# The last pair of rows of the first expert stage summed on TensorE, and the last pair's up matrices sent in halves

### Which function is being tuned?

```python
def reference(...):
    x = first_block(...)     # ... ends in moe (32 experts, top 2, width 512), then a final RMSNorm with final_norm_g
    return second_block(x, ...)

def second_block(x, ...):
    h = _rmsnorm(x, norm_mix_g[l])
    z = h @ w_in[l]
    q, k, v, f, u_ssm, g_attn, g_ssm = jnp.split(z, splits, axis=-1)
    ...
    x = x + mixed @ w_out[l]
    x = x + _hier_moe(_rmsnorm(x, norm_ffn_g[l]), ...)

# the expert layer of the second block; the first block's has the same form
    for e in range(N_EXPERTS_2):
        h = jax.nn.silu(xt @ w_gate[e]) * (xt @ w_up[e])
        y = y + combine[:, e:e + 1] * (h @ w_down[e])
```

### What was edited?

In stage one GpSimd no longer adds the last pair's rows in DRAM. VectorE makes a table of zeros and ones during pair 8 (`token_hot`), and at the entry TensorE multiplies it with the last pair's rows in SBUF and adds the rows read back from DRAM through the identity, in all 16 products of 512 columns; the entry's squares and gains read the sums from PSUM, a tile's square ahead of its gain. The read of the rows waits for 15 adds. The `u` weight is sent ahead of that read, into a place that is free once pair 13's down product is done, and the table load moves behind the last down product. In both stages the last pair's two up matrices are sent as first halves and then second halves, and TensorE starts when the first halves are there. The overflow loops of all engines are skipped as a whole when there is no block.

```diff
-YADDED = (16 * (NP // 2), 16 * (NP // 2))
+YADDED = {6: (16 * (NP // 2), 16 * (NP // 2 - 1)), 9: (16 * (NP // 2), 16 * (NP // 2))}
...
-                if nm == "u":
-                    sp.dma_start(tabs, Km).then_inc(S("tab_in"), 16)
...
+            if m == 6:
+                L(dve.memset(work[:, 3 * D:4 * D], 0.0))
...
-        OVER_UNITS = {unit: 3 * NE + at for at, unit in enumerate("abd")}
-        PLACE_ORDER = ([("ring", i) for i in (0, 1, 4, 5, 2, 3)] + [("more", 0)] + [("kept", i) for i in (2, 0, 1)],
+        OVER_UNITS = {unit: 3 * NE + 1 + at for at, unit in enumerate("abd")}
+        PLACE_ORDER = ([("ring", i) for i in (0, 1, 4, 5, 3, 2)] + [("more", 0)] + [("kept", i) for i in (2, 0, 1)],
...
+        token_hot = work[:, 10240:10752].rearrange("p (u s) -> p u s", s=SLOT)
+        last_token = work[:, 10752:10753]
+
+        def token_hot_dve(m):
+            dve = nc.vector
+            dve.wait_ge(S(f"rowtok{m}"), since(f"rowtok{m}") + 1)
+            link("dve", dve, dve.tensor_copy(last_token, rowtok[:, NP - 1:NP]))
+            for u in range(SEQ // SLOT):
+                dve.tensor_scalar(token_hot[:, u, :], row("iota_slot")[:, SLOT:P], float(SLOT * (u - 1)), last_token,
+                                  ALU.add, ALU.is_equal).then_inc(S("token_hot"), 1)
...
+                if p == NP - 1:
+                    pe.wait_ge(S(f"part{m}_up"), since(f"part{m}_up") + 32)
+                    linears = [unit_view(ff, UNIT_AT["b", e]) for e in (2 * p, 2 * p + 1)]
+                else:
+                    linears = landed_pair("b", p)
                 first_half = pair_up(1, xT, linears, ff, 0, KD // 2)
                 if p == 0 and m == 6:
                     first_half.then_inc(S("halfway6"), 1)
+                if p == NP - 1:
+                    landed_pair("b", p)
                 pair_up(1, xT, linears, ff, KD // 2, KD).then_inc(S(f"up{m}"), 1)
...
+                if p == 8 and m == 6:
+                    token_hot_dve(m)
...
-            for q in range(NP):
+            for q in range(NP - (m == 6)):
...
-            tail = len(UNITS) - 4
+            tail = len(UNITS) - 6
             for at in refills:
                 if at < tail:
                     unit_eaten(sp, m, at - n_places(ff))
                     load(at)
 
+            for at in (tail, tail + 1):
+                unit_eaten(sp, m, at - n_places(ff))
+            for half in range(2):
+                for at in (tail, tail + 1):
+                    kind, e = UNITS[at]
+                    cut = slice(KD * ff // 2 * half, KD * ff // 2 * half + KD * ff // 2)
+                    sp.dma_start(unit_view(ff, at)[:, cut], unit_source(ff, kind, wa, wb, wc, expert(e))[:, cut]).then_inc(
+                        S(unit_signal(m, ff, at) if half else f"part{m}_up"), 16)
+
             def load_rows(at, c0, c1, signal):
                 kind, e = UNITS[at]
                 sp.dma_start(by_rows(unit_view(ff, at))[:, c0:c1, :],
                              by_rows(unit_source(ff, kind, wa, wb, wc, expert(e)))[:, c0:c1, :]).then_inc(S(signal), 16)
 
             nc_ = ff // P
-            for pair, cuts, first in ((tail, (0, nc_ // 2, nc_), 0), (tail + 2, range(nc_ + 1), 1)):
+            for pair, cuts, first in ((tail + 2, (0, nc_ // 2, nc_), 0), (tail + 4, range(nc_ + 1), 1)):
...
-            with pe.Fori(0, OVER_MAX) as b:
-                with pe.If(b < blocks):
...
+            with pe.If(blocks > 0):
+                with pe.Fori(0, OVER_MAX) as b:
+                    with pe.If(b < blocks):
...
+        summed = lambda t: ps[:, 2 * t:2 * t + 2, :].rearrange("p a n -> p (a n)")
+
+        def add_last_pair(t):
+            for hf in range(2):
+                nc.tensor.matmul(ps[:, 2 * t + hf, :], token_hot[:, 2 * t:2 * t + 2, :].rearrange("p u s -> p (u s)"),
+                                 yb[:, 1, 512 * hf:512 * hf + 512], start=True, stop=False)
+
+        def add_rows_back(pe, t):
+            pe.wait_ge(S(f"xback_{t}"), since(f"xback_{t}") + 16 * T)
+            for hf in range(2):
+                last = nc.tensor.matmul(ps[:, 2 * t + hf, :], ident[:, :], xn[:, t, 512 * hf:512 * hf + 512], start=False,
+                                        stop=True)
+            last.then_inc(S("n7_summed"), 1)
+
         def entry_pe(pe):
-            keep_busy(4, 3)
+            pe.wait_ge(S("token_hot"), since("token_hot") + SEQ // SLOT)
+            pe.wait_ge(S("yready6"), since("yready6") + NE)
+            add_last_pair(0)
+            add_last_pair(1)
+            add_rows_back(pe, 0)
+            add_rows_back(pe, 1)
+            for t in (2, 3):
+                add_last_pair(t)
+                add_rows_back(pe, t)
             for t in range(T):
                 pe.wait_ge(S("n7_xn"), since("n7_xn") + t + 1)
                 pe.wait_ge(S("n7_xa"), since("n7_xa") + t + 1)
@@ -2489,28 +2547,32 @@
                     last = nc.tensor.transpose(ps[:, 2 * t + k // 4, (k % 4) * P:(k % 4) * P + P],
                                                xn[:, t, k * P:k * P + P], ident[:, :])
                 last.then_inc(S("n7_turned"), 1)
-                if t == 0:
-                    keep_busy(4, 1)
+
+        SQUARES = ((0, 0), (0, 1), (1, 0), (0, 2), (1, 1), (0, 3), (1, 2), (1, 3))
...
+            def square(kind, t):
+                i = SQUARES.index((kind, t))
                 if i >= 2:
                     act.wait_ge(S("n7_sumsq"), since("n7_sumsq") + i - 1)
-                nc.scalar.activation(junk[:, :] if i % 2 else junk2[:, 0:D], src, ACT.Square,
-                                     accum_out=st[:, 4 * (i % 2) + t:4 * (i % 2) + t + 1]).then_inc(S("n7_sumsq"), 1)
+                nc.scalar.activation(junk[:, :] if i % 2 else junk2[:, 0:D], summed(t) if kind == 0 else x[:, t, :],
+                                     ACT.Square, accum_out=st[:, 4 * kind + t:4 * kind + t + 1]).then_inc(
+                    S("n7_sumsq"), 1)
 
             def scale(t):
                 act.wait_ge(S("n7_rstd"), since("n7_rstd") + t + 1)
                 nc.scalar.activation(xn[:, t, 512:D], x[:, t, 512:D], ACT.Identity, scale=qn(t)).then_inc(S("n7_xa"), 1)
 
-            for t in range(T):
-                act.wait_ge(S(f"xback_{t}"), since(f"xback_{t}") + 16)
-                square(t, xn[:, t, :], 2 * t)
-                act.wait_ge(S("n7_added"), since("n7_added") + t + 1)
-                square(t, x[:, t, :], 2 * t + 1)
-                if t:
-                    scale(t - 1)
+            for kind, t in SQUARES:
+                if kind == 0:
+                    act.wait_ge(S("n7_summed"), since("n7_summed") + t + 1)
+                    square(0, t)
+                else:
+                    act.wait_ge(S("n7_added"), since("n7_added") + t + 1)
+                    square(1, t)
+                    if t:
+                        scale(t - 1)
             scale(3)
...
             def gained(t):
-                dve.wait_ge(S(f"xback_{t}"), since(f"xback_{t}") + 16)
-                dve.tensor_tensor(x[:, t, :], xn[:, t, :], final_g, ALU.mult).then_inc(S("n7_added"), 1)
...
+                dve.wait_ge(S("n7_sumsq"), since("n7_sumsq") + SQUARES.index((0, t)) + 1)
...
+            unit_eaten(sp, 6, len(UNITS) - PLACES1)
+            load_part(sp, True, 0, 1)
             rows_added(sp, 6, over_sp(sp, 6, a["w1"], a["w3"], a["w2"], FF1))
             for t in range(T):
                 sp.dma_start(xn[:, t, :], hres[t * P:t * P + P, :]).then_inc(S(f"xback_{t}"), 16)
+            sp.wait_ge(S("ysum6"), since("ysum6") + NE)
+            sp.dma_start(tabs, Km).then_inc(S("tab_in"), 16)
             for b in range(2):
                 sp.wait_ge(S(f"g_out{b}"), 16 * SS // 2)
                 sp.wait_ge(S(f"h_out{b}"), 16 * SS // 4)
             sp.wait_ge(S("t_out"), 16 * STEPS)
-            load_part(sp, True)
+            load_part(sp, True, 1)
```

More of the change, by code:

```diff
@@ L161, in shared_semaphores @@
         shared[f"w9_{i}"] = (f"w6_{i}", 16 * len(range(i + EXTRA1, 3 * NE, PLACES1)) + 16 * sum((at - EXTRA1) % PLACES1 == i for at in IN_HALVES))
-    shared["w9_x0"] = ("w6_x0", 16)
+    shared["part6_up"] = ("w6_x0", 16)
+    shared["w9_x0"] = ("w6_x0", 48)
+    shared["part9_up"] = ("w6_x0", 64)
     for i in range(4):
@@ L165, in shared_semaphores @@
     for i in range(2):
-        shared[f"part9_{i}"] = (f"x_tile_{i}", 64)
+        shared[f"part9_{i}"] = (f"x_tile_{i}", 48)
     for slot in range(RING):
@@ L170, in shared_semaphores @@
     shared["w_used1"] = ("w_used0", 16)
+    shared["token_hot"] = ("halfway6", 2)
+    shared["n7_summed"] = ("halfway6", 2 + SEQ // SLOT)
     return shared
@@ L354, in swap_halves, with load_part @@
                     S(f"swapped_{f % 2}"), 16)
[L356 to L359, removed]
+        def load_part(sp, part, first=0, last=None):
+            mine = [(i, chunk) for i, chunk in enumerate(chunks) if (i >= n_first) == part]
+            for i, (nm, w, c0, c1) in mine[first:last]:
```

(117 more changed lines are left out.)

24 lines of the change are left out of this document (2 added, 22 removed).

### What did one profiled run look like?

How to read it: one execution, slowest core, us unless ns; L and a number is a source line. 1 busy time by engine, 2 the same in 40 slices (tenths; PEclk the granted TensorE clock), 3 DMA queues, 4 the chain that set the end, 5 groups by cost and what they waited for, 6 DMA issues and landing times.

```text
span 1761.6 us, 24316 instructions
## 1 busy us (share of the span) xinstructions
PE 1586.2 (90%) x9925; PEld 756.4 (43%) x9925; DVE 530.2 (30%) x1161; ACT 325.3 (18%) x676; POOL 341.0 (19%) x345
## 2 busy tenths in 40 slices
PE   7999999999898998777777769999999999999886
PEld 4445666444544333222222226444444444644343
DVE  3864654744315120010100031623501014421110
ACT  3002543222312000000000030313510003111011
POOL 0121533697101010100001010014301010112112
PEclk9999999999998999999999979999999999899899
DMA  8333111253667999999999977931033354999996
GB/s 313 105 112 134 56 49 60 75 198 134 213 265 275 397 415 421 420 418 424 413 425 421 413 213 225 262 123 48 1 59 84 120 221 172 377 392 401 407 405 261
DMA packets 92987, 437.23 MB, mean 248 GB/s; under 512 B 13940, under 2 KB 21652, under 8 KB 66768
## 3 DMA queue, kind: packets, MB, share of 16 engines
q1 hardware_dynamic: 70000, 387.12, 56.4%
q0 software_dynamic: 13712, 30.74, 6.2%
q10 hardware_dynamic: 9168, 17.84, 2.7%
HBM read 410.98 MB, written 40.65 MB: 256 GB/s over the span
## 4 chain that ended last, share of the span: by engine, by line
PE 67%; DMA 20%; DVE 4%; issue 3%; ACT 2%; SPq 2%; POOL 2%; ACTq 0%; DVEq 0%; POOLq 0%
PE ps L288 27%; DMA ring<-in_w 10%; PE ps L1950 10%; PE ps L1957 6%; PE ps L1481 5%; DMA kept<-in_w 3%; DMA more<-in_w 3%; DMA kept<-in_w_expert_up 2%; PE ps L766 2%; PE ps L2584 2%; PE ps L771 2%; PE ps L1465 2%; PE ps L821 1%; PE ps L854 1%; PE ps L3093 1%
## 5 line engine op out<-in xcount | busy, mean ns | idle before, releaser
L1950 PE MATMUL ps<-ring,work 128*32 128x256 f32 (+1 forms) x2592 | 275.7, 493 | 32.7 <-issue 17.6
L288 PE MATMUL ps<-kept,ring 128*128 128x512 f32 x592 | 256.1, 593 | 4.3 <-DVE kept L1543 1.3
L288 PEld LDWEIGHTS ps<-kept,ring 128*128 128x128 f32 x592 | 111.8, 190 | 145.9 <-issue 142.0
L1950 PEld LDWEIGHTS ps<-ring,work 128*32 128x32 f32 x2592 | 97.0, 111 | 148.3 <-issue 123.5
L1957 PE MATMUL ps<-ring,work 128*32 128x512 f32 x928 | 131.7, 617 | 25.8 <-issue 25.8
L1950 PE MATMUL ps<-kept,work 128*32 128x512 f32 (+1 forms) x1056 | 131.5, 513 | 24.4 <-issue 12.2
L288 PE MATMUL ps<-ring,kept 128*128 128x512 f32 (+1 forms) x320 | 125.1, 550 | 0.6 <-PE ps L288 0.6
L2113 ACT ACTIVATE work<-ps,gslot 128x512 f32<-128x512 f32 x62 | 42.6, 688 | 410.4 <-PE ps L1957 410.4
L2138 DVE COPY work<-ps 128x512 f32<-128x512 f32 (+1 forms) x32 | 17.9, 558 | 304.5 <-PE ps L1988 304.5
L2175 POOL DMA_INDIRECT hres<-work,rowtok x16 | 25.4, 1588 | 420.9 <-ACT work L2113 357.0
L1957 PE MATMUL ps<-kept,work 128*32 128x512 f32 x448 | 74.6, 634 | 14.8 <-issue 14.8
(11 more groups left out here) (488 smaller groups left out, 2090.8 us busy)
## 6 DMA issues: line engine op xcount, KB each, us to landing
ring<-in_w SPq DMA_DIRECT2D x52, 2048.0 KB, 39.2
kept<-in_w SPq DMA_DIRECT2D x25, 2048.0 KB, 38.5
ring<-in_w_in SPq DMA_DIRECT2D x13, 2048.0 KB, 14.4
ring<-in_w_expert_up SPq DMA_DIRECT2D x22, 1024.0 KB, 27.4
ring<-in_w_expert_gate SPq DMA_DIRECT2D x20, 1024.0 KB, 29.7
more<-in_w SPq DMA_DIRECT2D x8, 2048.0 KB, 43.2
ring<-in_w_expert_down SPq DMA_DIRECT2D x16, 1024.0 KB, 29.1
ring<-in_w SPq DMA_DIRECT2D x10, 1024.0 KB, 9.5
```

The source lines that it names most:

```text
L288: last = nc.tensor.matmul(out_, l, r, start=i == 0, stop=i == len(pairs) - 1)
L1950: last = nc.tensor.matmul(ps[32 * j:32 * j + 32, bank, 0:ff], xT[:, k, 32 * j:32 * j + 32], views[j % 2][:, k * ff:k * ff + ff], start=k = ...
```

### How long did it take before?

| what | value |
|---|---|
| median time (lowest, highest) | 1765.17 us (1763.46, 1767.69) |
| the profiled execution: its own time, its span | 1763.44 us, 1761.6 us |
| PE busy, share of span | 1586.2 us, 90% |
| DVE, ACT, POOL busy | 530.2, 325.3, 341.0 us |
| 930 to 1016 us (last pairs of stage one): DMA share, rate, granted clock | 1.01, 417 GB/s, 0.96 |
| 1030 to 1056 us (entry of the second block): PE busy, granted clock, DMA rate | 11.45 us, 0.67, 199 GB/s |
| 1700 to 1741 us (last pairs of stage two): DMA share, rate | 1.02, 403 GB/s |
| the `u` weight, issue to landing | 2048 KB, 18.4 us |
| one pair's add of rows, issue to landing (median of 930 to 1060 us) | 11.3 us |

### Did it help?

The edit hardly moved the run time (+0.41%).

The kernel with the change takes 1773.06 us (median of 9 runs, 1769.43 to 1775.84) against 1765.5 us before (9 runs, 1762.91 to 1767.69): ratio 1.0041, 95% interval 1.0031 to 1.0052. It is slower by about 7.2 us by the ratio, 7.6 us by the medians. The profiled execution took 1771.87 us, with a span of 1770.0 us against 1761.6 us.

The account below looks back on a forecast made before the run. It took DMA to bound stage one's last pairs, then the entry's chain and the u weight's landing to end level. The u product 4 us earlier and under 1 us from stage two summed to about 5 us: 1760.2 us, 1755 to 1764.5.

Parts of the forecast that it names:

- the start of ScalarE's first square: Entry of the second block: first square starts at about 1034.5 us in place of 1038.57 us.
- The u weight sent ahead takes the 0.8 us by which it came last: Entry: taking the u weight off is worth only 0.8 us; the read can still start about 1028 us.
- The rows land 3.3 us after the read is issued: Entry: the read of the rows starts about 1028 us and lands about 3.3 us later.
- The first tile's six products take up to 5.5 us: Entry, TensorE: six products take up to 5.5 us at the fillers' pace, half that at the full clock.
- The chain behind the first square grows by 1 us: Entry: the 16.4 us from first square to chain end grow by about 1 us, a gain now following its square.
- The end of the stage takes TensorE about 5 us: End of stage one: TensorE passes it in about 5 us, before the first tile's products.
- The up halves give 2.7 us in stage one: Stage one: 3.42 us idle for the last up matrix mostly goes; last down product ends near 1025.5, not 1028.23 us.
- In stage two the halves don't bring the end earlier: Stage two: gives under 1 us, since its last chunk waits for its own DMA at 1741.18 us.
- The rival by which the kernel gets slower: Entry: u weight delays adds, sums at low clock (14.6 us), u product 3 us later, 1768.5 us; slower overall 0.07.

### Why was the prediction wrong?

The prediction was 1760.2 us, faster by 5 us; measured were 1773.06 us, slower by 7.2 us (ratio 1.0041, 1.0031 to 1.0052). The loss lies in the entry of the second block: from stage one's last down product to the u product (the first product of the second block) it took 27.57 us before and takes 36.70 us now, 9.1 us more. The main cause is two parts of the change that make each other worse. The u weight, sent ahead, fills the DMA engines while the last adds and the read of the rows need them, and the sum on TensorE can start only behind these adds and go on only behind the whole read.

The step that failed is the start of ScalarE's first square, of the first tile of summed rows. It was forecast for 1034.5 us, with the read started about 1028 us and landed 3.3 us later; it started at 1044.89 us, 10.4 us late. The read started 4.5 us late, at 1032.48 us, and all four tiles, for which TensorE waits, landed 10.3 us after that and not 3.3 us, 7.0 us more. From there to the square it took 2.1 us, 1.1 us less than the forecast leaves.

The parts of the stretch, by kernels in which one or more of them were undone or altered:

| last pair's add | u weight | wait of a tile's products | stretch, us | time over the kernel before (95%) |
|---|---|---|---|---|
| indirect DMA | behind the read | - | 27.76 | -0.07% (-0.16 to +0.03) |
| indirect DMA | ahead | - | 29.83 | +0.06% (-0.03 to +0.16) |
| TensorE | behind the read | own tile | 30.10 | +0.09% (0.00 to +0.19) |
| TensorE | behind the read | all four | 31.62 | +0.14% (+0.04 to +0.24) |
| TensorE | ahead | own tile | 33.72 | +0.40% (+0.26 to +0.54) |
| TensorE | ahead | all four (the change) | 36.70 | +0.41% (+0.31 to +0.52) |

In the traces the u weight ahead costs 2.1 us by itself, the sum on TensorE with its wait 3.9 us, and both together 8.9 us, 3.0 us more than the two costs by themselves. The wait for all four tiles is 3.0 us of the stretch with the u weight ahead and 1.5 us with it behind (36.70 against 33.72 us, 31.62 against 30.10 us), which is about half of these 3.0 us. The other half is left when each tile waits for its own read: the products with the table then start 5.96 us after the last down product with the u weight ahead, since the end of the stage waits for the adds, and 3.08 us with it behind. The timings agree for the sum and for the two together: with the u weight put back behind the read the loss fell from 0.41% to 0.14%, and with the DMA add as well to nothing. Two costs show in the traces and are not settled by the timings: the wait for all tiles with the u weight ahead (3.0 us), and the u weight ahead where the last pair is added by DMA (2.1 us; the intervals of the two kernels overlap). All kernels of the table have the up halves and the skipped loops.

**The u weight sent ahead takes the 0.8 us by which it came last, and the adds beside it still land by 1028 us: wrong, in the term for its DMA.** The prediction gave its 2 MB no price of their own; at the only rate that it names, the 417 GB/s of the expert stream, they would take some 5 us. The kernel before had the better row. Its rate while the u weight was moving, against that of the expert stream, each from the DMA view of a stretch (1045.5 to 1053 us, then 960 to 990 us):

```profile
DMA packets 510, 1.04 MB, mean 139 GB/s; under 512 B 0, under 2 KB 0, under 8 KB 510
q1 hardware_dynamic: 510, 1.04, 101.4%
...
DMA packets 1135, 12.58 MB, mean 419 GB/s; under 512 B 325, under 2 KB 325, under 8 KB 381
q1 hardware_dynamic: 844, 12.30, 96.3%
```

At 139 GB/s the u weight's 2 MB hold the DMA engines for about 15 us, not 5. It is a block of 512 columns of a wider matrix and comes in pieces of 2 KB (1.04 MB in 510 packets), while the experts' pieces average 14.6 KB (12.30 MB in 844). The size of the pieces is not what makes it slow, though. The same kernel also loads 512 columns of the first block's projection (here 45.5 to 49.5 us), and two other such blocks of the u weight's own matrix (1169 to 1174 us and 1320 to 1330 us), all in 2 KB pieces with the DMA engines full or nearly so:

```profile
DMA packets 789, 1.62 MB, mean 404 GB/s; under 512 B 0, under 2 KB 0, under 8 KB 789
q1 hardware_dynamic: 789, 1.62, 105.1%
...
DMA packets 630, 1.29 MB, mean 258 GB/s; under 512 B 0, under 2 KB 0, under 8 KB 630
q1 hardware_dynamic: 630, 1.29, 95.5%
...
DMA packets 830, 1.70 MB, mean 170 GB/s; under 512 B 2, under 2 KB 2, under 8 KB 830
q1 hardware_dynamic: 830, 1.70, 99.1%
```

So 2 KB pieces moved 404 GB/s from one matrix and 139 to 258 GB/s from the other. What in the other makes it slow (its rows of 4104 columns against 2816, the column at which a block starts, or something else) no run separates.

In the changed kernel, 1026.5 to 1032 us, the stream was this:

```profile
DMA packets 645, 1.05 MB, mean 191 GB/s; under 512 B 220, under 2 KB 220, under 8 KB 643
```

Pair 14's add and the one behind it had to share this stream. They took 11.1 and 9.7 us to land, and the read went out at 1032.48 us; with the u weight behind the read the last one took 5.8 us and the read went out at 1027.49 us. The Trainium skill, "Perfetto Trace Analysis", section "DMA Optimizations", says that larger DMAs use the memory's bandwidth better and gives 2 KB to 4 KB or 8 KB as an example of a step that can gain much. This trace shows little room for that step: 2 KB pieces moved 404 GB/s beside 419 GB/s at 14.6 KB, and the 139 GB/s of the u weight do not come from it.

**The rows land 3.3 us after the read is issued: wrong, by a wait in the diff that the prediction overlooked.** The 3.3 us are from the issue of the read to the first square, so one tile's. The products wait for 64 counts of one shared semaphore, which is all four tiles, 2 MB. In the changed kernel they came 8.74 us after the last of the four issues, with the rest of the u weight still moving at first. With the u weight behind the read the full count still took 7.24 us from the last issue. With the u weight ahead and a semaphore for each tile the wait vanished and the stretch fell by 3.0 us (36.70 to 33.72). The Trainium skill, "DMA: Bandwidth & Descriptors", section "Why a DMA increments its semaphore by 16 and not by 1", asks for one semaphore per transfer in flight, since an intermediate value of a shared one doesn't tell which bytes landed; the changed kernel shares one among four reads and waits for the full count. What a wait for a part of the shared count would have let through no run here shows.

**The first tile's six products take up to 5.5 us, the pace of the six fillers (products that keep TensorE busy): wrong, 7.2 us.** The profile counts instructions, and a product of this size is two of them: four products with the table stand as x8. "x6" of the fillers were three products. So the sixteen products are 32 instructions; the first eight took 5.87 us at a granted clock of 0.62 (5.17 to 6.70 us in the other kernels), the others 0.43 us each at 1.00, 3.70 us for eight and 1.72 us for four. Two tiles' table products stand ahead of the first sum. Where nothing waited for the read (the u weight behind it, a semaphore for each tile), the first square started 7.18 us after the first product (1029.95 to 1037.13 us). In the changed kernel it was 10.52 us (1034.37 to 1044.89 us) with the wait for the read, and there the table products were not what bounded: they ended 2.56 us before the read was back. The 1037.13 us are no earlier than the 1037.15 us of the kernel with the DMA add and the u weight behind, whose read went out 6.1 us later. That is where the gain of leaving out one DMA add went: the read does go out earlier, and TensorE's products, which start 3.1 us behind the last down product, take all of it.

**The chain behind the first square grows by 1 us: wrong, it grew by 3.** It took 16.39 us before and 19.43 us after (1044.89 to 1064.32 us). The prediction counted the gain that now follows its square. It left out that tiles two and three are summed in series with that chain: ScalarE waited 1.28 and 0.67 us for them, and TensorE's last sum ended at 1053.38 us, 8.5 us after the first square started.

**The end of the stage takes TensorE about 5 us: it depends on the adds, which the step left out.** TensorE's idle time behind the last down product was 6.66 us in the change, where GpSimd first had to see the adds landed, and 3.03 us with the u weight behind the read. In the change the wait for the read hid it. With the u weight ahead and a semaphore for each tile it was what bounded: the last add landed at 1031.52 us, GpSimd passed it on, and the products started at 1033.49 us.

**The up halves give 2.7 us in stage one: right in sign, too large in size.** The idle time of 3.42 us for the last up matrix vanished and came back as waits for the down matrices, of 0.76 and 0.30 us. With both other parts undone the last down product ended 1.4 us earlier than before (1026.83 us against 1028.23 us) and the kernel took 1763.21 us against 1764.76 us, ratio 0.9993 (0.9984 to 1.0003), which doesn't clear noise. With the u weight ahead the end was 1027.72 us with halves and 1027.79 us without.

**In stage two the halves don't bring the end earlier: right.** The last chunk waits 0.35 to 0.42 us for its own DMA in every kernel. Its tail got 0.6 us longer (21.04 us against 20.42 us), 0.3 us more in the two kernels with the DMA add and 0.5 to 0.7 us in the five with the sum on TensorE. All seven have the new outer condition around the overflow loops, which no run undid by itself, so that the cause stays open.

**The rival by which the kernel gets slower: half right.** It named the u weight delaying the adds, all sixteen products at the low clock and the u product 3 us later than before, 1768.5 us. The adds were delayed, and the u product came 8.6 us later (1064.42 against 1055.80 us). But the low clock met only the first four products, and they cost nothing there, as the read came later still; what the rival lacked is the wait for all four tiles and the longer chain behind the first square.

One part came back that no step had: the u product takes 27.77 us after and 29.50 us before. By the stretches of the two kernels the granted clock was 0.89 in the 28 us ahead of it and 1.00 in it, where it had been 0.67 and 0.94 before. The products kept TensorE busy (20.33 us of 28, against 11.45 us of 20). Of the five kernels with the sum on TensorE four had 27.76 to 27.77 us; the fifth, with the u weight behind the read and a semaphore for each tile, had 29.83 us, so it can't be relied on.

### What carries over to other kernels?

Price a transfer by a row of the same transfer or of the same matrix, not by the rate of its neighbours, nor by piece size alone: this weight held the DMA engines for three times its share of bytes, blocks of another matrix in pieces of the same 2 KB did not, and sent "ahead" of a short critical read it delays just that read. Before work is moved from DMA to TensorE, count its instructions as the profile does, place them, and ask what their first one waits for: an add of 5 us in DRAM was saved, and table products behind the end of the stage, an all-tiles wait and sums in series with the squares took more. Look at which semaphore count a consumer waits for; a shared one turns the first tile's landing into the last one's.

### What did the runs show of the hardware?

- With the DMA engines full, 2 KB pieces moved 404 GB/s from one matrix (512 columns of rows of 2816) and 139, 170 and 258 GB/s from another (512 columns of rows of 4104); pieces of 14.6 KB on average moved 419 GB/s, all in the same kernel.
- An add of rows in DRAM landed in 4.96 us on quiet DMA engines (share 0.37), in 9.71 and 11.1 us beside the u weight.
- A product of 128x512 in f32 with 128 rows is two instructions of 0.43 us each at a granted clock of 1.00; the first four products behind 3 to 7 us of idle time took 5.17 to 6.70 us in place of 3.4 us.
- The 128 instructions of the u product took 27.77 us at a granted clock of 1.00 and 29.50 us at 0.94.
